# Hybrid decoder trunk on eight cores: the second half of a mixer tile's gated work moved into the next tile, attention norm and scores moved forward

## What was changed

The second pair of tiles 1 and 2 (scans, end values, differences, their exponentials and the products for query and key, in `LATE`) is no longer done behind the tile's residual adds, but in the next step: the scans before the first masks, the products after the first pair's states. The gated outputs `og` leave the `Db` buffer, the second half of the forget projection comes after the first output chain, and GpSimd's work on the second pair is put later. In the last step, the sums for the norm X0 come first and the norm is applied before and after the second gating, the first pair's scans come ahead of the mix, and the first block of attention scores comes ahead of the output projection; the other blocks are placed between tile 3's pieces, the last of them after the head sums. The squares of the norms m2, m3 and X0 get four buffers instead of two.

```diff
 SUMMED = ("X1", "X2", "X3", "F0", "F1")
+SQ4 = ("m2", "m3", "X0")
...
         mixL = xview(0, 4096, BF16, "p (h t) -> p h t", h=4)
-        og = [Db[:, 0], Db[:, 1], xview(4, 2048), xview(6, 2048)]
...
 
         def sq_at(n, kc):
+            if n in SQ4:
+                return (sq[kc % 4] if kc % 4 < 2 else sqm[:, kc % 4 - 2, :])
...
@@ -630,62 +646,59 @@
                     fold_attention()
                     return
 
+                def sums_of(*kcs):
+                    for kc in kcs:
+                        sums(nxt, kc)
+
+                early = i == 3
                 f_proj(T, 0, "G")
                 f_proj(T, 1, "G")
                 kd_T(4 + m, 0, "G")
                 scores(m, 0, "G")
                 scores(m, 1, "G")
                 updates(m, 0)
+                head("q", 0)
+                sums_of(*((0, 1) if early else ()))
+                head("q", 1)
+                sums_of(*((2, 3) if early else ()))
+                chain(m, 0)
                 f_proj(T, 2, "G")
+                sums_of(*((4, 5) if early else ()))
                 f_proj(T, 3, "G")
-                chain(m, 0)
-                head("q", 0)
-                sums(nxt, 0)
-                head("q", 1)
-                sums(nxt, 1)
+                sums_of(*((6, 7) if early else ()))
+                head("q", 2)
                 kd_T(4 + m, 1, "G")
                 scores(m, 2, "G")
                 scores(m, 3, "G")
-                head("q", 2)
-                sums(nxt, 2)
                 head("q", 3)
-                sums(nxt, 3)
+                sums_of(*(() if early else (0, 1)))
                 updates(m, 1)
                 head("g", 0)
-                sums(nxt, 4)
+                sums_of(*(() if early else (2, 3)))
                 head("g", 1)
-                sums(nxt, 5)
+                sums_of(*(() if early else (4, 5)))
                 if i == 1:
                     fold()
                 chain(m, 1)
                 o_sums(m, 0)
                 head("g", 2)
-                sums(nxt, 6)
+                sums_of(*(() if early else (6,)))
                 head("g", 3)
-                sums(nxt, 7)
+                sums_of(*(() if early else (7,)))
                 o_sums(m, 1)
                 for n in range(4):
                     v_proj(T, n, "G")
                 if i < 3:
                     p_proj(i + 1)
+                else:
+                    att_scores(0, 0, "L01")
                 for dc in range(8):
-                    out_proj(m, dc, "OUT")
+                    out_proj(m, dc, "OUT" if i < 3 else "OUT2")
 
             p_proj(0)
             for i in range(4):
                 body(i)
 
-
-            def att_scores(a, n, name, pairs=(0, 1)):
-                need_hT(f"X{a}")
-                pe.wait_ge(a_in, 16)
-                k = 4 * a + n
-                for hp in pairs:
-                    b = take(("S", a, n, hp), name, (s_p, 4 * k + 2 * hp + 2))
-                    for kc in range(8):
-                        ins = pe.matmul(bank[b], hq[a % 2][:, kc, 128 * n:128 * n + 128], A1[:, kc, 512 * hp:512 * hp + 512],
-                                        start=(kc == 0), stop=(kc == 7))
-                    ins.then_inc(full[b], 1)
 
             def att_T(a, n, name):
                 k = 4 * a + n
...
@@ -710,26 +723,25 @@
             scores(3, 0, "L01")
             scores(3, 1, "L01")
             updates(3, 0)
-            att_scores(0, 0, "L34")
+            att_scores(0, 1, "L34")
             chain(3, 0, "L01")
             kd_T(7, 1, "L2")
             scores(3, 2, "ST")
             scores(3, 3, "ST")
-            att_scores(0, 1, "L34")
+            att_scores(0, 2, "L34")
             updates(3, 1)
             att_T(0, 0, "L2")
             chain(3, 1, "L01")
             o_sums(3, 0)
+            o_sums(3, 1)
+            att_scores(0, 3, "L01")
             att_T(0, 1, "L2")
-            o_sums(3, 1)
-            sums_one("X1")
-            att_scores(0, 2, "L01")
-            for dc in range(4):
+            for dc in range(8):
                 out_proj(3, dc, "LO")
-            att_T(0, 2, "LO")
-            att_scores(0, 3, "L01")
-            for dc in range(4, 8):
-                out_proj(3, dc, "LO")
+                if dc == 1:
+                    sums_one("X1")
+                if dc == 3:
+                    att_T(0, 2, "LO")
 
             def ff1(c, fc, name):
                 q, a = divmod(c, 4)
...
@@ -1045,18 +1060,22 @@
                 tanh_f(T, 1)
                 kdT_copy(4 + m, 0)
                 states_bf(m, 0, 0)
-                tanh_f(T, 2)
-                tanh_f(T, 3)
+                if m in LATE:
+                    exps(m, 1)
                 for n in range(1, 4):
                     states_bf(m, 0, n)
                 if i == 1:
                     scale_pool()
                 silu_q(i, 0)
                 silu_q(i, 1)
+                tanh_f(T, 2)
                 o_square(m, 0)
+                tanh_f(T, 3)
+                if i == 3:
+                    rs(nxt)
+                silu_q(i, 2)
                 kdT_copy(4 + m, 1)
                 states_bf(m, 1, 0)
-                silu_q(i, 2)
                 silu_q(i, 3)
                 silu_g(i, 0)
                 for n in range(1, 4):
@@ -1069,24 +1088,28 @@
                 o_square(m, 1)
                 silu_g(i, 2)
                 silu_g(i, 3)
-                if i == 3:
+                if i < 3:
+                    rs(nxt)
+                    copy_v(T, 0)
+                    ln_f(T, 0)
+                    copy_v(T, 2)
+                    o_log(m)
                     o_rms(m)
-                else:
-                    rs(nxt)
-                copy_v(T, 0)
-                ln_f(T, 0)
-                copy_v(T, 2)
-                if i == 3:
-                    rs(nxt)
-                else:
-                    o_rms(m)
-                if i < 3:
                     copy_p(i + 1, range(3))
-                exps(i, 0)
-                if i < 3:
+                    exps(i, 0)
                     copy_p(i + 1, (3,))
-                ln_f(T, 1)
-                exps(i, 1)
+                    ln_f(T, 1)
+
+            def last_tail():
+                ln_f(7, 0)
+                o_log(2)
+                copy_v(7, 0)
+                o_rms(2)
+                copy_v(7, 2)
+                exps(3, 0)
+                ln_f(7, 1)
+                att_exp(0, 0)
+                exps(3, 1)
 
 
             def att_exp(at, n):
...
@@ -1121,27 +1144,28 @@
                 a.copy(PT[at % 2][:, :, 128 * n:128 * n + 128],
                        bank_bf[b].rearrange("p (j t) -> p j t", j=8)).then_inc(s_pt, 1)
             kdT_copy(7, 0)
             for n in range(4):
                 states_bf(3, 0, n)
-            att_exp(0, 0)
+            att_norm(0, 0)
+            att_exp(0, 1)
             o_square(3, 0)
             kdT_copy(7, 1)
             states_bf(3, 1, 0)
-            att_norm(0, 0)
-            att_exp(0, 1)
+            att_norm(0, 1)
+            att_exp(0, 2)
             for n in range(1, 4):
                 states_bf(3, 1, n)
             att_T(0, 0)
             o_square(3, 1)
-            att_norm(0, 1)
+            o_log(3)
             o_rms(3)
             att_T(0, 1)
+            att_norm(0, 2)
+            att_exp(0, 3)
             rs("X1")
-            att_exp(0, 2)
-            att_norm(0, 2)
             att_T(0, 2)
-            att_exp(0, 3)
             att_norm(0, 3)
             for at in range(4):
                 att_T(at, 3)
...
                     v.wait_ge(s_g, 4 * m + h + 1)
-                    if h < 2:
-                        v.wait_ge(s_ke, 2 * (4 + m) + 2)
+                    if h < 2 and m:
+                        wait_full(("out", m - 1, 7))
...
                     b, _ = fills["os", m, h]
                     v.wait_ge(s_og, 4 * m + h + 1)
...
                 v.wait_ge(s_ln, 4 * (4 + i) + h + 1)
                 v.wait_ge(s_ke, 2 * (4 + i) + h // 2)
-                if i and h < 2:
...
+                    mult_ke(t, 1)
+                    mult_kx(t, 1)
+
+                if m in LATE:
+                    scan(m, 2)
+                    scan(m, 3)
+                    extract(m, 1)
+                    sub(m, 1)
+                mask_scores(m, 0)
+                mask_scores(m, 1)
+                states(m, 0)
+                if m in LATE:
+                    second_pair(m)
+                o_gate(m, 0)
+                mask_scores(m, 2)
+                mask_scores(m, 3)
+                states(m, 1)
+                if i == 1:
+                    for g in range(4):
+                        b = wait_full(("wf", 1, g))
+                        v.tensor_copy(wreg[:, OUT0 + 1, 4 + g, :], bank[b]).then_inc(s_wfd, 1)
+                if i < 3:
+                    o_gate(m, 1)
+                    wait_full(("v", T - 1, 3))
+                    next_norm(0, 1)
+                    copy_v(T, 1)
```

(183 more changed lines are left out.)

## The computation

```python
h = rmsnorm(x, norm_mix_g)
q_pre, f_pre, i_pre, g_pre, p = split(h @ w_in)
f = lb + (1 - lb) * sigmoid(f_pre); log_f = log(f); k = 1 - f; q = silu(q_pre)
# HGRN2, 4 heads of 128, in chunks: b = cumsum(log_f) within a chunk
o = (masked q k^T with decay exp(b_t - b_s)) @ i_pre + (q * exp(b)) @ state
state = exp(b_last) * state + (k * exp(b_last - b))^T @ i_pre
o_a = rmsnorm(o per head) * hgrn_norm_g * silu(g_pre)
o_b = (trailing means of p over 2, 4, 8, 16 tokens - p) @ w_pool * pool_scale
x = x + concat(o_a, o_b) @ w_out
# cross-attention into 256 memory tokens, 4 heads of 256
hq = rmsnorm(x, norm_x_g); x = x + softmax(hq @ w_xq @ k^T / 16) @ v @ w_xo
hf = rmsnorm(x, norm_ffn_g); x = x + relu(hf @ w_ff1)**2 @ w_ff2
y = rmsnorm(x, final_norm_g)
```

## The kernel as it stood

| | |
|---|---|
| median of 3 runs | 1053.41 us (1051.56 to 1055.47) |
| span of the profiled execution, slowest core | 1053.3 us (cores: 1046.3 to 1053.3) |
| TensorE matmul busy | 960.1 us, 91% |
| VectorE, ScalarE, GpSimd busy | 450.5, 388.9, 456.8 us |
| chain that ended last: TensorE, VectorE, ScalarE, issue | 79%, 9%, 4%, 4% |
| mean granted TensorE clock, median of the two dies | 0.969 and 0.968 of full speed |

### Its profile

The page is one execution under the profiler, slowest core; times in us unless marked ns, Lnnn a source line. Parts: engine busy times, 40 slices in busy tenths (PEclk is TensorE's granted clock), DMA queues, the critical chain, the costliest instruction groups (busy, mean ns, idle before and its releaser), DMA issues.

```text
span 1053.3 us, 17597 instructions; the slowest of 8 cores (1046.3 to 1053.3 us)
## 1 busy us (share of the span) xinstructions
PE 960.1 (91%) x4837; PEld 455.6 (43%) x4837; DVE 450.5 (43%) x720; ACT 388.9 (37%) x748; POOL 456.8 (43%) x462
## 2 busy tenths in 40 slices
PE   3788787899899897699999999999999999999995
PEld 1244543444454443344444444444444444444453
DVE  3667529334836729565543333111111111112345
ACT  2657334346436354465664211111111111111342
POOL 1636148166274573848842454333333333323210
PEclk9899898989989999799999999999999999999998
DMA  8999830391130032007006640008101300000224
GB/s 188 236 213 208 146 61 1 120 179 33 62 100 2 5 133 64 2 1 160 2 1 94 112 77 1 2 1 137 24 1 21 61 1 1 1 1 1 81 81 160
DMA packets 17318, 72.94 MB, mean 69 GB/s; under 512 B 2640, under 2 KB 4816, under 8 KB 13136
## 3 DMA queue, kind: packets, MB, share of 16 engines
q0 software_dynamic: 5184, 32.70, 18.7%
q1 hardware_dynamic: 12048, 39.13, 11.9%
HBM read 89.85 MB, written 14.68 MB: 99 GB/s over the span
## 4 chain that ended last, share of the span: by engine, by line
PE 79%; DVE 9%; issue 4%; ACT 4%; DMA 2%; DVEq 0%; POOL 0%; SPq 0%; ACTq 0%; POOLq 0%
PE psum L367 31%; PE psum L749 20%; PE psum L686 6%; PE psum L704 5%; PE psum L606 3%; PE psum L356 2%; PE psum L528 2%; DVE sb_scr L1214 2%; PE psum L801 2%; PE psum L479 2%; DVE sb_scr L1392 2%; PE psum L421 1%; PE psum L382 1%; DVE sb_scr L1245 1%; DMA sb_xt<-xp 1%
## 5 line engine op out<-in xcount | busy, mean ns | idle before, releaser
L367 PE MATMUL psum<-sb_scr,sb_wreg 128*128 128x512 bf16 x1264 | 295.4, 387 | 10.0 <-ACT sb_scr L1015 3.5
L1382 DVE TENSOR_TENSOR sb_xt<-sb_xt,psum 128x512 f32<-128x512 f32 x184 | 124.1, 685 | 314.3 <-PE psum L749 284.4
L1886 POOL TENSOR_TENSOR sb_scr<-sb_scr 128x512 bf16<-128x512 f32 x128 | 132.5, 1039 | 253.1 <-ACT sb_scr L1168 253.1
L1168 ACT ACTIVATE sb_scr<-psum 128x512 f32<-128x512 f32 x128 | 76.4, 597 | 346.8 <-PE psum L367 325.7
L367 PEld LDWEIGHTS psum<-sb_scr,sb_wreg 128*128 128x128 bf16 x1264 | 123.9, 99 | 164.7 <-issue 26.8
L749 PE MATMUL psum<-sb_scr,sb_wreg 128*128 128x512 bf16 x736 | 162.6, 379 | 0.2
L1676 POOL TENSOR_TENSOR sb_scr<-sb_xt 128x512 bf16<-128x512 f32 (+1 forms) x84 | 89.9, 1096 | 54.8 <-PE psum L356 43.1
L1214 DVE SCALAR_TENSOR_TENSOR sb_scr<-sb_xt,sb_gains,psum 128x512 bf16<-128x512 f32 x128 | 87.0, 742 | 60.2 <-ACT psum L840 60.2
L749 PEld LDWEIGHTS psum<-sb_scr,sb_wreg 128*128 128x128 bf16 x736 | 72.0, 98 | 87.3 <-issue 1.7
L686 PE MATMUL psum<-sb_wreg,sb_scr 128*128 128x512 bf16 x256 | 62.7, 399 | 6.7 <-DVE sb_scr L1214 6.3
L382 PE MATMUL psum<-sb_wreg,sb_scr 128*128 128x512 bf16 x256 | 58.2, 379 | 4.2 <-ACT sb_scr L868 4.2
(11 more groups left out here) (155 smaller groups left out, 1122.4 us busy)
## 6 DMA issues: line engine op xcount, KB each, us to landing
sb_wreg<-w_ff POOLq DMA_DIRECT2D x12, 1024.0 KB, 14.1
sb_xt<-xp SPq DMA_DIRECT2D x16, 512.0 KB, 9.1
sb_xt<-x SPq DMA_DIRECT2D x16, 512.0 KB, 15.4
y<-sb_xt SPq DMA_DIRECT2D x16, 512.0 KB, 3.0
sb_scr<-w_ff POOLq DMA_DIRECT2D x4, 1024.0 KB, 20.8
sb_wreg<-w_in POOLq DMA_DIRECT2D x3, 1024.0 KB, 30.4
sb_wreg<-w_in POOLq DMA_DIRECT2D x4, 512.0 KB, 9.2
sb_wreg<-w_xk POOLq DMA_DIRECT2D x2, 1024.0 KB, 18.5
```

The lines of the kernel that those rows point to most:

```text
L367: ins = pe.matmul(bank[b], w[:, kc, c0:c0 + 128], src[:, kc, :], start=(kc == 0), stop=(kc == 7))
L1168: a.activation(out=rtmp[i % 3], in_=bank[b], func=AF.Relu).then_inc(s_relu, 1)
L1382: v.tensor_tensor(x[:, dc, :], x[:, dc, :], bank[b], ALU.add).then_inc(s_res, 1)
L1886: p.tensor_tensor(uT[c % 2][:, fc, :], r, r, ALU.mult).then_inc(s_u, 1)
```

## Expected

TensorE was taken to bound almost everywhere, a chain through VectorE around the last mixer tile and attention's start. Terms 7 + 3.4 + 3 + 2.7 - 5 gave about 11 us saved: 1042.5 us, range 1033 to 1053.

## On the chip

The kernel now needs 1.5% less time.

The changed kernel took 1039.20 us (median of 4 runs, 1037.37 to 1039.95) beside 1054.44 us for the kernel before on the same chip: ratio 0.9854, 95% interval 0.9834 to 0.9873, by which it is about 15.4 us or 1.5% faster (the medians differ by 15.24 us). The time is inside the predicted range and the forecast direction was right; where the time came from was not.

A forecast was written before the change was run, and what follows sets the result against it.

The forecast's parts named there:

- Moving the pair: Mixer tile starts: TensorE's 2.72 us residual wait is given back, against 5 us charged in tiles two and three.
- The stalls that were charged: Tiles two and three: the moved pair delays mask and state work the output chain awaits, 2.5 us a tile.
- Waits for the residuals and the norm after the last tile's projection: Before attention's first scores: TensorE's waits of 4.73 + 6.67 us become about 4, saving 7 us.
- Filling the head-norm wait: Before the last mix: scores fill VectorE's 6.22 us wait for ScalarE's head norm, saving about one block, 3.4 us.
- The clock term: Start of attention: the first score block, 5.35 us against 3.40 later, and slow neighbours speed up, saving 3 us.

## Afterwards

### Why the total was right and the split wrong

The prediction forecast 1042.5 us, 11 us faster; measured were 15.4 us by the ratio (1054.44 to 1039.20, ratio 0.9854). The main cause of the outcome is the second pair of heads moved out of the residual adds of tiles 1 and 2, the largest of three shares. With that alone undone the kernel took 1048.29 beside 1056.05 us (ratio 0.9915), so it is worth 0.9915 - 0.9854 = 0.61%, 6.4 us. With the last tile as before (the norm X0, the scans and the attention scores of the last step back in their old places) it took 1045.91 us (ratio 0.9894), and with both undone 1052.70 us (0.9960); between these two the pair is worth 0.66%, 7.0 us. The early norm, scans and scores of the last tile are worth 4.2 to 4.8 us (0.9894 - 0.9854 and 0.9960 - 0.9915), and the new order inside the steps 4.2 us (1 - 0.9960). That the three add up to the whole lies in how they are formed; what the runs show is that a part undone alone and undone beside the other gives nearly the same.

Each ratio has an interval of about 0.2 to 0.3% to either side, so a share is known to some 3 us only. The kernel with the pair undone is clear of the changed one, but its interval overlaps that of the kernel with the last tile undone (0.9887 to 0.9943 and 0.9867 to 0.9920). The spans of all cores rank these two: run by run their average is 1042.8 to 1043.7 us with the pair undone and 1039.6 to 1041.0 us with the last tile undone, on the same chip. The order of the last two shares is open.

- **Moving the pair (forecast: 2.7 us gained, 5 us lost to stalls).** This step failed, in both terms. The gain was sized by the one wait of 2.72 us at the start of tile 3. It is larger because the waits are at two tile starts, and because TensorE ran slow behind them: in the row of that 2.72 us wait itself fifteen matmuls take 4.96 us, where 3.40 is full speed. From the first key transposes of step 2 to those of step 3, one core was idle for 7.15 us with the pair in its old place and for 2.05 us with it moved, and its busy time for the same matmuls was 63.45 and 59.85 us, at granted clocks of 0.89 and 0.97 against 1.00. The stalls that were charged did not come in step 2: moved, it took 62.0 us, whatever the last tile looked like. In step 3 the moved pair cost nothing with the last tile as before (55.3 us both ways) and about 2 us beside the early norm (59.5 against 57.4). The wait of 2.16 us for ScalarE in that step is not the pair's: with the pair in its old place it is still 2.0 us.
- **Waits for the residuals and the norm after the last tile's projection (forecast: 11.4 us become about 4, 7 saved).** The waits came out as forecast: 4.73 and 6.67 us became 0.23 and 4.27 us, 6.9 us saved.
- **Filling the head-norm wait (forecast: 3.4 us).** This step failed. The prediction took VectorE's 6.22 us wait before the last mix for idle time of TensorE. The trace of before shows that TensorE had a block of scores there already, and then waited 0.69 us, which is all that could be saved:

```profile
451.52 4.43 PE L686 MATMUL psum<-sb_wreg,sb_scr 128*128 128x512 bf16 x16
456.64 1.02 PE L606 MATMUL psum<-sb_scr,sb_wreg 128*128 128x512 bf16 x4 [0.69 <-DVE sb_xt L1378]
```

- **The clock, and what the last tile gave in the end (the forecast's 7 + 3.4 + about 3 us of clock, some 13).** Measured 4.2 to 4.8 us. The clock term failed too. From the first key transposes of step 3 to the first output matmul of attention tile 0, one core's TensorE shows the same 563 matmuls in the changed kernel (first row) and with the last tile as before (second row):

```profile
341.74:454.20 112.46, 101.48 (x563) 50.70 (x562) 76.60 (x133) 64.89 (x135) 73.67 (x67) 0.91 0.18 55
340.42:459.60 119.18, 101.61 (x563) 50.63 (x562) 75.79 (x133) 62.57 (x133) 77.49 (x67) 0.90 0.17 52
```

Idle time falls from 17.57 to 10.98 us, by 6.6 us; busy time falls by 0.13 us, so on balance the clock gave back nothing. The slow time moved: behind the last tile's projection the granted clock is 0.87 in place of 0.81, but in step 3 from the second pair's transposes on it is 0.92 in place of 1.00. There the early norm's log stands in ScalarE's list ahead of a SiLU that TensorE waits 2.16 us for, and eight matmuls behind that wait took 3.59 us in place of 1.89. The block of scores ahead of the projection fills some of step 3's idle time: with the scores alone put back, that core was idle for 5.89 us of the step, in the changed kernel for 3.38 us. Behind that stretch the changed kernel took 577.3 us and the one with the last tile as before 574.9 us (medians of the cores). These 2.4 us lie between the 6.6 us and the 4.2 to 4.8 us of the total; whether they are the change's own is not shown.
- **The new order inside the steps (forecast: nothing).** The sum had no term for it. With both other parts undone the kernel was still 0.40% faster (ratio 0.9960, interval 0.9943 to 0.9977). Each core's waits of the output chain for ScalarE's state copies fell from 3.4 to 0.8 us; the rest of the 4.2 us is not shown.

So two errors of about 9 us each, one for the pair and one for the last tile, cancelled, and 4 us that had no term made up the difference: that the total came near was luck. What would have caught the first is in the traces of before: the time of the matmuls right behind a wait, and the other tile starts. What would have caught the second is one look at TensorE's timeline beside VectorE's idle time. Since the residual wait of a tile and the slow clock behind it ended together, how much of the pair's 6.4 us is the one and how much the other is known for one core and step 2 only: 5.10 us less idle and 3.60 us less busy time (3.53 and 2.87 us with the last tile as before on both sides).

```profile
350.00:355.00 5.00, 4.68 (x14) 1.79 (x15) 3.79 (x5) 3.51 (x4) 4.38 (x8) 0.66 0.00 0
```

The Trainium skill, "TensorE: Matmul & The Clock Gate", section "What's actually happening", says that the rate of TensorE's clock is set by how busy the array has lately been; these two stretches agree with that. The slow matmuls do not follow every such wait, though: at the start of tile 3 a wait of 2.38 us was followed by sixteen matmuls in 5.25 us before, and one of 2.40 us by sixteen in 3.61 us, full speed, with both parts undone. What made these two differ is not shown.

### What to carry to other kernels

In a tile's tail, work that only the next half tile needs should not stand between the adds that give banks back: here it cost not the two scans' 2.3 us but 6 to 7 us over two tiles (known to some 3 us), by the waits and by the slow matmuls behind them. An engine's wait is worth only what the bounding engine loses at the same time, so both timelines are read side by side before a wait is counted as a gain. When a change has several parts, undo them one at a time and together; here that showed a nearly right total made of wrong terms. Where the parts are as small as the intervals, the spans of all cores and the lengths of stages with equal work rank them better than the slowest core's time.

### What the runs showed of the hardware

Small VectorE instructions took long beside GpSimd. With the second pair put back among the residual adds, VectorE's timeline:

```profile
341.04 3.65 DVE L1417 TENSOR_TENSOR_SCAN sb_scr<-sb_smask,sb_scr 128x512 f32<-128x512 bf16 x2
...
345.19 1.22 DVE L1429 COPY sb_hv<-sb_scr 128x16 f32<-128x16 f32 x1
...
346.43 1.01 DVE L1432 TENSOR_TENSOR sb_hv<-sb_scr 128x8 f32<-128x8 f32 x1
```

and GpSimd's of the same time and core:

```profile
341.65 1.95 POOL L1849 TENSOR_TENSOR sb_scr<-sb_scr,sb_hv 128x512 bf16<-128x512 bf16 x1
343.57 2.81 POOL L1853 TENSOR_TENSOR sb_scr<-sb_scr,sb_hv 128x1024 bf16<-128x1024 bf16 x1
346.34 2.08 POOL L1727 TENSOR_TENSOR sb_scr<-sb_xt 128x512 bf16<-128x512 f32 x2
```

A copy of 16 elements took 1.22 us where such a copy took 0.17 us at other times, and an 8-element subtraction 1.01 us in place of 0.17; the two scans took 3.65 us, where 2.33 us is the time when GpSimd is idle, and GpSimd's multiplications of 1.95 and 2.81 us take 1.04 and 1.90 us in the changed kernel's trace. The copy ends as GpSimd's multiplication does, at 346.41 and 346.38 us. The Trainium skill, "SBUF — State Buffer", section "SBUF: two separate sides", says that GpSimd and a VectorE instruction in a two-port mode, or with two SBUF inputs beside a GpSimd instruction that reads SBUF, share a pair of ports which whoever starts first holds for the whole instruction while the other stands; these rows agree with that. Here it went with longer scans ahead of the residual adds.

A wait of just over 1 us in attention, for ScalarE's normalized exponentials, is on all eight cores of both kernels. On one core it left the granted clock at 1.00 in the kernel before (1.04 us, first row) and was followed by a clock of 0.69 in the changed kernel (1.08 us, in the second row; the third is behind it):

```profile
565.00:570.00 5.00, 3.68 (x19) 1.77 (x19) 0.85 (x2) 3.42 (x7) 1.06 (x2) 1.00 0.99 162
```

```profile
540.00:545.00 5.00, 3.69 (x19) 1.61 (x17) 0.95 (x3) 4.37 (x12) 0.83 (x2) 0.97 0.92 182
545.00:550.00 5.00, 5.00 (x17) 1.96 (x16) 0.32 (x1) 0.91 (x2) 1.26 (x2) 0.69 1.11 195
```

Behind the attention's start the changed kernel took 577.3 us against 574.9; the stretch above is part of that. The same wait does not always cost the same: with the last tile put back, this stretch took 574.6 to 576.6 us on the eight cores of one execution, so 1 to 2 us of such a comparison need not be the change's own.
